# A two-block transformer layer on one core: first steps of the attentions, signals between engines, the place of top-k's scores, quarters of the first weight chunk, and the order in the norms' joints

### Which function is being tuned?

```python
def first_block(x, ...):                    # x: (1, 256, 1024)
    xn = rmsnorm(h, norm1_w[l])
    qd, kd, vd, qc, kc, vc, gd, gc = jnp.split(xn @ w_in[l], IN_SPLITS, axis=-1)
    o_d = diff_attention(...)               # 8 heads, two maps each, rmsnorm of each head's output
    o_c = chunk_attention(...)              # 8 heads, relative bias
    merged = sigmoid(gd + b) * (o_d @ w_branch_diff[l]) + sigmoid(gc + b) * (o_c @ w_branch_chunk[l])
    h = h + merged @ w_out[l]
    h = h + peer(rmsnorm(h, norm2_w[l]), ...)   # scores, top-k, 16384 single-neuron experts (u, v)
    return rmsnorm(h, final_norm_w)

def second_block(x, ...):
    x = x + 0.5 * rms_norm(swiglu(rms_norm(x, ffn1_pre_g[l]), ...), ffn1_post_g[l])
    y = hybrid_mixer(rms_norm(x, mix_pre_g[l]), ...)   # RG-LRU beside a sliding-window attention
    x = x + rms_norm(y, mix_post_g[l])
    x = x + 0.5 * rms_norm(swiglu(rms_norm(x, ffn2_pre_g[l]), ...), ffn2_post_g[l])
    return x
```

### What was edited?

The first half of the first chunk comes as two quarters, each behind one of the two loads of `x`, and is split by quarters. In the attention of 24 steps lambda's small operations move ahead of the splits of later chunks, ScalarE's split of one chunk moves behind the first exponentials, and the heads are transposed by pairs inside the last step. In the branches the gate product moves ahead of a split, and each half of a `bc` chunk has its own signal. The first half of the first `pu` chunk's tiles moves ahead of top-k's scores, the second half between them. In the joints the two halves' sums of squares go into the mean one after the other, some splits move, and the root is applied before the second half's product. In the mixer's attention a read of a projection moves behind the first weights.

```diff
@@ -271,3 +271,3 @@
         raw_in = [sem(f"raw_in{k}") for k in range(RING)]
-        first_in = sem("first_in")
+        first_in = [sem(f"first_in{k}") for k in range(TT)]
         first_high = sem("first_high")
@@ -375,2 +375,5 @@
         oq_ok = sem("oq_ok")
+        first_half = sem("first_half")
+        late_in = sem("late_in")
+        bc_half = sem("bc_half")
 
@@ -383,4 +386,5 @@
             for tt in range(TT):
+                q = slice(tt * (CW // 4), tt * (CW // 4) + CW // 4)
                 sp.dma_start(resid[:, tt, :], A["x"][tt * P:tt * P + P, :]).then_inc(x_in[tt], 16)
-            sp.dma_start(raw[:, 0, 0:CW // 2], stream[0][:, 0:CW // 2]).then_inc(first_in, 16)
+                sp.dma_start(raw[:, 0, q], stream[0][:, q]).then_inc(first_in[tt], 16)
             sp.dma_start(raw[:, 0, CW // 2:], stream[0][:, CW // 2:]).then_inc(raw_in[0], 16)
@@ -624,6 +628,11 @@
             act.wait_ge(col_in, 16)
-            normed(0, UN["qkd"], range(0, 2))
-            act.wait_ge(first_in, 16)
-            act.copy(wh[:, 0, 0:CW // 2], raw[:, 0, 0:CW // 2]).then_inc(first_high, 1)
-            normed(0, UN["qkd"], range(2, KD))
+            def first_quarter(n):
+                q = slice(n * (CW // 4), n * (CW // 4) + CW // 4)
+                act.wait_ge(first_in[n], 16)
+                act.copy(wh[:, 0, q], raw[:, 0, q]).then_inc(first_high, 1)
+
+            first_quarter(0)
+            normed(0, UN["qkd"], range(0, 4))
+            first_quarter(1)
+            normed(0, UN["qkd"], range(4, KD))
             act.wait_ge(raw_in[0], 16)
@@ -637,2 +646,6 @@
                 ahead(j)
+            act.wait_ge(par1, 80)
+
+            act.wait_ge(lam_s, 2)
+            act.activation(lams[:, 2:4], lams[:, 0:2], ACT.Exp).then_inc(lam_e, 1)
             for c in range(CH["vd"], CH["vd"] + 4):
@@ -643,8 +656,5 @@
             read_acc(vc, "vc", banks=2, bank=mb)
-            act.wait_ge(par1, 80)
 
-            act.wait_ge(lam_s, 2)
-            act.activation(lams[:, 2:4], lams[:, 0:2], ACT.Exp).then_inc(lam_e, 1)
-
-            def attention(count, n0, sb_, pb_, pt_, mx_, r_, rr_, blocks_of, out_of, beside, sink=False):
+            def attention(count, n0, sb_, pb_, pt_, mx_, r_, rr_, blocks_of, out_of, beside, sink=False,
+                          opening=None, closing=None):
                 def exps(n):
@@ -678,2 +688,4 @@
                 exps(1)
+                if opening is not None:
+                    opening()
                 for n in range(count):
@@ -685,2 +697,4 @@
                     beside(n)
+                if closing is not None:
+                    closing()
                 output(count - 1)
@@ -691,3 +705,3 @@
                     ahead(CH["qkc"] + n // 2 + 1)
-                if n % 2 == 1 and n >= 11:
+                if n % 2 == 1 and 11 <= n < 23:
                     gate_bias((n - 11) // 2)
@@ -701,7 +715,7 @@
 
-            ahead(CH["qkc"])
             attention(24, 0, s_sb, p_sb, pT, smx, rs, rr, lambda n: (1 if n < 16 else 2) * (1 + n % 2),
                       lambda n: (1, y[:, n % 2, n // 2 * P:n // 2 * P + P]) if n < 16 else
-                      (2, oc[:, n % 2, (n - 16) // 2, :]), beside=gates_beside)
-            transposed(odh, odl, KD)
+                      (2, oc[:, n % 2, (n - 16) // 2, :]), beside=gates_beside,
+                      opening=lambda: ahead(CH["qkc"]), closing=lambda: transposed(odh, odl, KD))
+            gate_bias(6)
             gate_bias(7)
@@ -1011,3 +1025,3 @@
 
-                v.engine_nop().then_inc(t_in, 2)
+                v.engine_nop().then_inc(t_in, 1)
 
@@ -1075,5 +1089,6 @@
 
-            def both_halves():
+            def second_half(width=D, factor=1.0):
 
-                link(v.tensor_tensor(ssq[:, 1:2], ssq[:, 1:2], ssq[:, 2:3], ALU.add))
+                k = (ROOT / factor) ** 2
+                link(v.scalar_tensor_tensor(var[:, 1:2], ssq[:, 2:3], k / width, var[:, 1:2], ALU.mult, ALU.add))
 
@@ -1092,13 +1107,17 @@
                 root(0, 1)
-                next_resid(v.scalar_tensor_tensor(resid[:, 0, :], scratch[:, 0, :], rstd[:, 0:1],
-                                                  resid[:, 0, :], ALU.mult, ALU.add))
+                v.scalar_tensor_tensor(resid[:, 0, half(0)], scratch[:, 0, half(0)], rstd[:, 0:1],
+                                       resid[:, 0, half(0)], ALU.mult, ALU.add).then_inc(first_half, 1)
+                next_resid(v.scalar_tensor_tensor(resid[:, 0, half(1)], scratch[:, 0, half(1)], rstd[:, 0:1],
+                                                  resid[:, 0, half(1)], ALU.mult, ALU.add))
                 squares(1)
-                v.tensor_tensor(scratch[:, 1, half(0)], acc[:, 2, :], wb[:, half(0)], ALU.mult)
-                squares(1)
-                both_halves()
-                v.tensor_tensor(scratch[:, 1, half(1)], acc[:, 3, :], wb[:, half(1)], ALU.mult).then_inc(wb_used, 1)
                 mean(1, 2, factor=factor)
+                v.tensor_tensor(scratch[:, 1, half(0)], acc[:, 2, :], wb[:, half(0)], ALU.mult).then_inc(late_in, 1)
+                squares(1)
+                second_half(factor=factor)
                 root(1, 2)
-                v.wait_ge(wb_used, nwb[0])
+                v.wait_ge(late_in, 1)
                 apply_root(1)
+                v.tensor_tensor(scratch[:, 1, half(1)], acc[:, 3, :], wb[:, half(1)], ALU.mult).then_inc(late_in, 1)
+                v.wait_ge(late_in, 2)
+                v.engine_nop().then_inc(wb_used, 1)
 
@@ -1127,2 +1146,3 @@
                 squares(1)
+                mean(1, 2, factor=factor)
                 v.tensor_tensor(scratch[:, 1, half(0)], acc[:, 2, :], wb[:, half(0)], ALU.mult)
@@ -1132,4 +1152,3 @@
                 v.tensor_tensor(scratch[:, 1, half(1)], acc[:, 3, :], wb[:, half(1)], ALU.mult).then_inc(wb_used, 1)
-                both_halves()
-                mean(1, 2, factor=factor)
+                second_half(factor=factor)
                 root(1, 2)
@@ -1164,7 +1183,12 @@
             v.wait_ge(col_in, 16)
-            normed(0, UN["qkd"], range(0, 2))
-            v.wait_ge(first_high, 1)
-            v.tensor_tensor(wl[:, 0, 0:CW // 2], raw[:, 0, 0:CW // 2], wh[:, 0, 0:CW // 2].bitcast(F32),
-                            ALU.subtract).then_inc(first_low, 1)
-            normed(0, UN["qkd"], range(2, KD))
+            def first_quarter(n):
+                q = slice(n * (CW // 4), n * (CW // 4) + CW // 4)
+                v.wait_ge(first_high, n + 1)
+                v.tensor_tensor(wl[:, 0, q], raw[:, 0, q], wh[:, 0, q].bitcast(F32),
+                                ALU.subtract).then_inc(first_low, 1)
+
+            first_quarter(0)
+            normed(0, UN["qkd"], range(0, 4))
+            first_quarter(1)
+            normed(0, UN["qkd"], range(4, KD))
             v.wait_ge(w_high, 1)
@@ -1203,5 +1227,3 @@
                 ahead(4 + j)
-            for c in range(CH["vd"], CH["qkc"]):
-                ahead(c)
-
+            ahead(CH["vd"])
             v.wait_ge(lam_e, 1)
@@ -1209,2 +1231,4 @@
             link(v.tensor_scalar(lams[:, 5:6], lams[:, 4:5], -LAM_INIT, None, ALU.add))
+            for c in range(CH["vd"] + 1, CH["qkc"]):
+                ahead(c)
             v.wait_ge(rb_ok, 1)
@@ -1259,6 +1283,7 @@
                     for k in {21: range(0, 4), 22: range(4, 12), 23: range(12, 16)}[n]:
-                        tt, h = k // 8, k % 8
+                        tt, h = k % 2, k // 2
                         o = y[:, tt, h * P:h * P + P]
-                        ins = v.scalar_tensor_tensor(o, o, so[2][:, k:k + 1], subw[:, :], ALU.mult, ALU.mult)
-                        if h == 7:
+                        ins = v.scalar_tensor_tensor(o, o, so[2][:, tt * 8 + h:tt * 8 + h + 1], subw[:, :],
+                                                     ALU.mult, ALU.mult)
+                        if k % 4 == 3:
                             ins.then_inc(t_in, 1)
@@ -1291,7 +1316,7 @@
             for u in range(4):
-                ahead(CH["bd"] + u)
                 if u == 0:
-                    transposed(och, ocl, 4)
-                    v.wait_ge(t_low, 4 + 2)
+                    v.wait_ge(t_low, 4)
                     v.wait_ge(gate_ok, 1)
+                else:
+                    ahead(CH["bd"] + u)
                 n = UN["bd"] + u
@@ -1300,2 +1325,6 @@
                                 gate[:, 2 * u:2 * u + 2, :], ALU.mult).then_inc(u_free, 1)
+                if u == 0:
+                    ahead(CH["bd"])
+                    transposed(och, ocl, 4)
+                    v.wait_ge(t_low, 4 + 2)
             for u in range(4):
@@ -1304,3 +1333,6 @@
                 n = UN["bc"] + u
-                v.wait_ge(c_done, CH["bc"] + u // 2 + 1)
+                if u % 2 == 0:
+                    v.wait_ge(bc_half, u // 2 + 1)
+                else:
+                    v.wait_ge(c_done, CH["bc"] + u // 2 + 1)
                 gslice = gate[:, 8 + 2 * u:10 + 2 * u, :]
@@ -1316,6 +1348,6 @@
```

(76 more changed lines are left out.)

### What does the profiler show before the change?

The page is one execution under the profiler, slowest core; times in us unless marked ns, Lnnn a source line. Parts: engine busy times, 40 slices in busy tenths (PEclk is TensorE's granted clock), DMA queues, the critical chain, the costliest instruction groups (busy, mean ns, idle before and its releaser), DMA issues.

```text
span 1510.5 us, 26985 instructions
## 1 busy us (share of the span) xinstructions
PE 1488.0 (99%) x10806; PEld 1374.6 (91%) x10806; DVE 1072.6 (71%) x1579; ACT 731.3 (48%) x852; POOL 295.8 (20%) x306
## 2 busy tenths in 40 slices
PE   8999999999999999999999999999999999999998
PEld 8988998999999999998888888888999888899986
DVE  6667666699999989946555565566877476787753
ACT  5366653545454455444444444445444457744441
POOL 2000000011100111125676656550000010000000
PEclk9999999999999999999999999999999999999999
DMA  8644344477666777898888888875555543445552
GB/s 307 205 151 140 116 164 166 169 245 244 231 228 205 250 230 278 274 335 288 293 289 291 291 294 287 288 273 181 196 196 195 195 161 112 154 168 196 179 187 80
DMA packets 56553, 329.76 MB, mean 218 GB/s; under 512 B 7520, under 2 KB 7568, under 8 KB 25088
## 3 DMA queue, kind: packets, MB, share of 16 engines
q1 hardware_dynamic: 36144, 259.01, 50.2%
q0 software_dynamic: 20304, 69.21, 12.7%
HBM read 294.64 MB, written 33.55 MB: 217 GB/s over the span
## 4 chain that ended last, share of the span: by engine, by line
PE 95%; DVE 2%; ACT 2%; issue 0%; DMA 0%; ACTq 0%
PE ub L1867 17%; PE ub L1869 17%; PE ub L1868 17%; PE acc L1869 11%; PE acc L1867 11%; PE acc L1868 11%; PE acc L2099 3%; PE acc L1979 1%; PE mb L2003 1%; PE mb L1869 1%; PE mb L1868 1%; PE mb L1867 1%; PE mb L1989 0%; ACT wh L550 0%; DVE wl L947 0%
## 5 line engine op out<-in xcount | busy, mean ns | idle before, releaser
L947 DVE TENSOR_TENSOR wl<-raw,wh 128x2048 fp32r<-128x2048 f32 x244 | 568.9, 2334 | 211.0 <-ACT wh L550 141.2
L1867 PE MATMUL ub<-xh,wh 128*128 128x256 f32 x2168 | 611.7, 282 | 1.8 <-DVE wl L1167 1.7
L1869 PE MATMUL ub<-xh,wl 128*128 128x256 f32 x2168 | 604.1, 279 | 0.0
L1868 PE MATMUL ub<-xl,wh 128*128 128x256 f32 x2168 | 604.1, 279 | 0.0
L1867 PEld LDWEIGHTS ub<-xh,wh 128*128 128x128 f32 x2168 | 409.7, 189 | 9.7 <-issue 5.3
L550 ACT CAST wh<-raw 128x2048 fp32r<-128x2048 f32 x184 | 350.6, 1907 | 126.5 <-DMA raw<-in_wstream 126.5
L1868 PEld LDWEIGHTS ub<-xl,wh 128*128 128x128 f32 x2168 | 409.5, 189 | 0.1
L1869 PEld LDWEIGHTS ub<-xh,wl 128*128 128x128 f32 x2168 | 408.0, 188 | 0.0
L1867 PE MATMUL acc<-wh,ah 128*128 128x512 f32 x512 | 199.6, 390 | 0.0
L1868 PE MATMUL acc<-wl,ah 128*128 128x512 f32 x512 | 199.5, 390 | 0.0
L1869 PE MATMUL acc<-wh,al 128*128 128x512 f32 x512 | 199.5, 390 | 0.0
(11 more groups left out here) (375 smaller groups left out, 1765.3 us busy)
## 6 DMA issues: line engine op xcount, KB each, us to landing
raw<-in_wstream SPq DMA_DIRECT2D x244, 1024.0 KB, 5.0
gates<-gst POOLq DMA_DIRECT2D x16, 1024.0 KB, 14.6
gl_in<-gates POOLq DMA_DIRECT2D x64, 256.0 KB, 3.9
hidden<-hid POOLq DMA_DIRECT2D x60, 256.0 KB, 4.9
hid<-hidden POOLq DMA_DIRECT2D x60, 256.0 KB, 3.8
resid<-in_x SPq DMA_DIRECT2D x2, 512.0 KB, 4.0
raw<-in_wstream SPq DMA_DIRECT2D x2, 512.0 KB, 6.0
rb<-in_rel POOLq DMA_DIRECT2D x1, 1024.0 KB, 6.0
```

The costliest lines, as they stand in the source:

```text
L947: v.tensor_tensor(wl[:, slot, :], raw[:, slot, :], wh[:, slot, :].bitcast(F32), ALU.subtract).then_inc(w_low, 1)
L1867: pe.matmul(dst, sh, mh, start=first, stop=False)
L1868: pe.matmul(dst, sh, ml, start=False, stop=False)
L1869: return pe.matmul(dst, sl, mh, start=False, stop=last)
```

### How long did it take before?

| | |
|---|---|
| time, median of 3 runs | 1515.65 us (1511.87 to 1516.97) |
| the profiled execution's own time | 1512.06 us |
| its span | 1510.5 us |
| TensorE (PE) busy | 1488.0 us, 99% of the span |
| VectorE (DVE), ScalarE (ACT) busy | 1072.6 us (71%), 731.3 us (48%) |
| share of the chain that ended last | PE 95%, DVE 2%, ACT 2% |
| subtraction of one whole chunk (DVE), cast of one (ACT) | 2334 ns, 1907 ns in the mean |
| PE busy in the first 20 us | 13.56 us |

### What did the forecast say?

TensorE, busy 99% of the span, was taken as the bound, so only its waits could go: 2.3 + 1.6 + 1.1 + 0.4 = 5.4 us, counted as 4.8, giving 1515.65 - 4.8 = 1510.8 us, range 1507.5 to 1514.5.

### Faster or slower?

The kernel needs nearly the same time, 0.4% less.

| | before | changed |
|---|---|---|
| time, median of 10 runs | 1512.48 us (1511.52 to 1516.97) | 1507.96 us (1504.58 to 1511.38) |
| ratio, 95% interval | | 0.996 (0.9947 to 0.9972) |
| the profiled execution, its span | 1512.06 us, 1510.5 us | 1509.21 us, 1507.6 us |
| PE busy | 1488.0 us | 1486.2 us |

What follows compares the result with a forecast made beforehand.

Steps and rivals of the forecast that it cites:

- the scores' wait of 0.7 us: TensorE's wait at top-k's scores, to be filled with a weight tile; all 0.7 us counted as gone.
- strongest way to slower: Scores some 2 us later delay top-k's indices (2 us lost), by-pair transposes await last head's norm (5 us): 1518 us; slower 0.05.
- Gate, last attention step: Gate's 0.9 us wait gets its own signal, last attention step's 0.7 us the heads' transposes; both counted as gone.
- First steps of the two attentions: Waits of 1.1 and 0.9 us for VectorE, which did chunk splits first; moving these behind gains 1.6 of 2.0 us.
- Joints: One small dependent operation of each late half goes, root applied ahead of a product: 0.8 of 1.3, 0.3 of 1.8 us.
- Start: 1.7 us wait for first half chunk's low part; quarters start TensorE earlier, most returns as a wait: 0.4 us gained.

Runs made afterwards that it cites:

- third trace: The changed kernel run again with no edit, the last of its three traced executions: 1505.0 us.

### Why the direction was right and the sum was not

**Main cause.** By the ends of the weight chunks, the change shortens the stretches that it touches by about 6 us together (TensorE's waits there shrink by some 4.5 us), and 3.6 to 3.9 us of this are lost again at top-k, because the change puts weight tiles ahead of the last scores. Net of this some 2 to 3 us are left: two executions, each with the longer of two steps from matmul to matmul in one feed-forward network (5.65 instead of 5.44 us a chunk), took 1512.06 us before and 1509.21 us after, and about 1 us of that difference is the same difference of steps in the output and query projections. The rest of the measured 4.5 us between the medians (ratio 0.996, 0.9947 to 0.9972) goes with the length of that step, which differs from execution to execution. The prediction counted 4.8 us; that the measured 4.5 us lie close to it is luck, as its sum lacks the loss at top-k and has nothing of the steps.

**The step that failed: the scores' wait of 0.7 us was counted as a gain, and the loss that the move causes at top-k was left out of the sum.** TensorE gained 0.54 us at the scores and lost 3.6 us later. Top-k on VectorE is one chain of some 175 us that begins with the scores, and one of its first steps is a chunk split that waits for ScalarE's cast, which stands behind the copy of the last scores. With two weight tiles ahead of them, the last scores were copied at 284.29 us instead of 283.74 us, though TensorE was 4.3 us earlier; the chain ended at 459.1 instead of 459.4 us, and TensorE, now 4.9 us ahead, waited 1.7 us for `gate_t` and 1.6 us for `g`, both results of top-k. With the scores alone put back, both waits went and the lead of 3.7 us stayed whole through top-k. With the scores alone moved in the kernel before, both waits appeared and it took 1515.51 us, 1.0022 of before (1.0005 to 1.0039).

The prediction named this as its strongest way to slower, with 2 us of loss, and gave slower 0.05: the mechanism was seen, but its price was about half. It saw the scores some 2 us later, behind one weight tile. That fits their first half; the last scores, for which the cast waits, stand behind two tiles, and were copied 4.9 us later where they alone were moved. The other half of that way to slower, 5 us for paired transposes that wait for the last head's norm, did not come: no such wait is in the changed kernel's traces.

**The other terms.** None of these parts was put back alone. The gains are read from the ends of the same chunks in the first traces of the two kernels, and come out alike, within 0.2 us, in all five traces that have them.
- Gate, last attention step: counted 0.9 and 0.7 us. Measured 1.33 and 1.13 us; the last step also lost a 0.2 us wait. A 0.5 us wait in the branch projection, for the gate product that now goes ahead of a split, was not counted and gave 0.75 us.
- First steps of the two attentions: 1.6 of 2.0 us were counted. The mixer's gave all of its 0.9 us (1.0 us by the chunks' ends); that of 24 steps gave 0.13 us. Of the latter the prediction said that VectorE did chunk splits first. In the trace before, VectorE stood idle for 3.31 us until ScalarE's exponential for lambda, and it was ScalarE that did a chunk's cast ahead of the first exponentials. In the changed kernel VectorE reaches its first weights 1.4 us sooner, but the cast that moved behind the exponentials comes late, the split waits 1.97 us for it, and the second step's weights are begun at 97.13 us instead of 96.48 us: the first step's wait of 1.1 us is gone, and a wait of 1.0 us stands at the second step.
- Joints: 0.8 of 1.3 us and 0.3 of 1.8 us counted; about 0.7 us (0.4 us of it shown as a shorter wait) and 0.3 to 0.4 us measured.
- Start: 0.4 us counted, none found. The second half of `x` now lands behind a quarter of weights, TensorE waits 1.6 us for it, and the wait for the low part falls from 1.7 to 0.5 us. The first projections end 0.36 to 0.73 us later than in the first trace before in five traces with the quarters, and 0 to 0.70 us later in three without, the first trace among them.

**The starting point.** The prediction took its 4.8 us off 1515.65 us, the median of three runs, while the waits that it added up came from an execution of 1512.06 us; ten runs had a median of 1512.48 us. The predicted 1510.8 us thus stood only 1.7 us under the kernel before, and the measured time, 1507.96 us, is at the low edge of its range, 1507.5 to 1514.5 us.

**What fills the gap between 2 to 3 and 4.5 us.** In each feed-forward network 18 chunks take 5.44 us each (the short step) or 5.65 us (the long step), which is worth 3.9 us. The kernel before took 1512.06 us with the long step in one network and 1517.58 us with it in both; the changed kernel 1509.21 and 1509.03 us with it in one and 1505.0 us with it in none, the waits at top-k being there in all three. The output and query projections have the same two steps, worth about 1 us: the kernel before with nothing but the scores moved was 1.1 us ahead there, in code that it shares with the kernel before.

The step does not look like a draw for each execution in every place. In the query projection it was short in all five traces with the scores moved and long in all three with the scores in their old place; in the second network it was long in the two traces of the kernel before and in that with the scores alone moved, and short in the three of the changed kernel. In the first network both kinds of kernel had both.

Over all timed executions the kernel before had a mean of 1512.2 us (46) and the changed one of 1507.4 us (18), more than the waits explain. Whether the changed code makes the short step likelier, or the sample did, stays open: the changed kernel with the scores put back, whose trace is 2.5 us further ahead after top-k, was only 0.7 us faster at the median (1506.5 against 1507.21 us), with the long step in both networks of the one trace taken. The shortest times fit the traces better: 1507.36 us before (the least of 46), 1504.58 us changed (of 18) and 1502.15 us with the scores put back (of 10), 2.8 and 2.4 us apart.

### What carries over to other kernels?

Work put ahead of an operation to fill a wait can delay everything that hangs on that operation: before filling a short wait, look up which long chain on another engine begins there and how much slack its end has (here 3 us, for a fill of two weight tiles that take 5.4 us). What is gained upstream beyond that slack is worth nothing behind the point where the other engine's chain sets the time, unless the start of that chain moves as well. And where single executions lie 4 us apart, compare two traces chunk by chunk before putting a total down to the code.

### What did the runs show of the hardware that was not expected?

The same stream of matmuls (128x128 weights, 256 columns, f32) runs at 113 or at 118 ns from one to the next, at a granted clock of 1.00 in both, and keeps its value for up to 100 us (18 chunks of 5.65 us). In the feed-forward networks' first products of all eight traces the value changes only where something comes between the matmuls: in the changed kernel's first trace the first network went over to the long step at its fifth chunk, behind an interval of 192 ns; in its third trace the same code at the same place, behind an interval of 192 ns too, stayed at the short one. With transposes added every fourth chunk, one of six such breaks changed the value. What chooses it no run here shows.

PE counts as busy for the whole of a stretch at either step (80.00 of 80 us with 681 matmuls, and with 708). The Trainium skill, Perfetto Trace Analysis, section Identifying the Most-Contended Engine, says that the share of time in which matmuls are busy is no good measure of how close TensorE is to its limit, because they are pipelined; these rows agree, and here it was the count of matmuls in a stretch that told the two apart.
